# A state-space stage reordered: evictions and a cast ahead of the norm's root, the silu of z at the head of the next group, projection steps and first operations moved

**Profile.** The page is one execution under the profiler, slowest core; times in us unless marked ns, Lnnn a source line. Parts: engine busy times, 40 slices in busy tenths (PEclk is TensorE's granted clock), DMA queues, the critical chain, the costliest instruction groups (busy, mean ns, idle before and its releaser), DMA issues. The chain is left out here.

```text
span 3542.7 us, 48233 instructions
## 1 busy us (share of the span) xinstructions
PE 3289.7 (93%) x18404; PEld 2867.9 (81%) x18404; DVE 2542.8 (72%) x4360; ACT 1617.8 (46%) x2671; POOL 555.1 (16%) x365
## 2 busy tenths in 40 slices
PE   7997998997999988999998998999997999999997
PEld 3877987775889877787875886899896888999996
DVE  2646886254877876887885435699995887888886
ACT  3434342325555544665565323333664444444444
POOL 0211010000433320000000000455100111222220
PEclk9998999998999989999999999999999999999999
DMA  5101010342111111111113234334467998999994
GB/s 217 43 24 54 31 37 19 119 168 95 48 49 48 48 26 60 49 57 53 52 53 114 88 120 196 126 130 149 144 217 286 362 352 334 351 358 351 347 358 153
DMA packets 152468, 521.20 MB, mean 147 GB/s; under 512 B 19136, under 2 KB 66096, under 8 KB 132400
## 3 DMA queue, kind: packets, MB, share of 16 engines
q1 hardware_dynamic: 133808, 383.90, 30.6%
q0 software_dynamic: 18432, 134.23, 10.2%
HBM read 474.01 MB, written 44.06 MB: 146 GB/s over the span
## 5 line engine op out<-in xcount | busy, mean ns | idle before, releaser
L366 PE MATMUL ps<-hT_high,ring_twin 128*128 128x384 f32 (+1 forms) x1768 | 691.7, 391 | 70.7 <-DVE ring_twin L3273 32.7
L368 PE MATMUL ps<-hT_high,ring_twin 128*128 128x384 f32 (+1 forms) x1768 | 649.1, 367 | 0.0
L367 PE MATMUL ps<-hT_low,ring_twin 128*128 128x384 f32 (+1 forms) x1696 | 620.4, 366 | 0.0
L366 PEld LDWEIGHTS ps<-hT_high,ring_twin 128*128 128x128 f32 x1768 | 343.7, 194 | 127.0 <-DVE ring_twin L3273 38.2
L368 PEld LDWEIGHTS ps<-hT_high,ring_twin 128*128 128x128 f32 x1768 | 341.9, 193 | 31.7
L367 PEld LDWEIGHTS ps<-hT_low,ring_twin 128*128 128x128 f32 x1696 | 330.1, 195 | 28.8 <-issue 2.9
L366 PE MATMUL ps<-ex_vh,ex_al 128*128 128x512 f32 x768 | 300.9, 392 | 19.4 <-DVE ex_al L2812 19.4
L2331 POOL TENSOR_TENSOR pr_wl<-pr_w,pr_wh 128x1024 fp32r<-128x1024 f32 x58 | 147.3, 2541 | 1019.4 <-ACT pr_wh L2390 1019.4
L367 PE MATMUL ps<-ex_vl,ex_ah 128*128 128x512 f32 x768 | 301.4, 392 | 0.0
L368 PE MATMUL ps<-ex_vh,ex_ah 128*128 128x512 f32 x768 | 301.3, 392 | 0.0
L2667 POOL DMA_INDIRECT ex_uv<-in_peer_uv,rows_at x128 | 175.6, 1372 | 801.2 <-DVE ex_acc L2771 561.4
(11 more groups left out here) (610 smaller groups left out, 7602.1 us busy)
## 6 DMA issues: line engine op xcount, KB each, us to landing
ex_v<-in_peer_uv SPq DMA_DIRECT2D x128, 512.0 KB
pr_w<-in_peer_u SPq DMA_DIRECT2D x64, 512.0 KB, 3.9
ex_u<-in_peer_u SPq DMA_DIRECT2D x64, 512.0 KB, 7.5
ring<-in_w_in_ma SPq DMA_DIRECT2D x48, 512.0 KB, 3.3
gates_by_expert<-sg_gbuf SPq DMA_DIRECT2D x6, 4096.0 KB, 15.0
ex_g<-gates_by_expert SPq DMA_DIRECT2D x32, 768.0 KB, 9.0
ring<-in_w_in_hg SPq DMA_DIRECT2D x40, 512.0 KB, 3.3
ring<-in_w_merge SPq DMA_DIRECT2D x36, 512.0 KB, 3.7
```

The source lines that it names most:

```text
L366: pe.matmul(out, a[1], b[0], start=start, stop=False)
L367: pe.matmul(out, a[0], b[1], start=False, stop=False)
L368: return pe.matmul(out, a[0], b[0], start=False, stop=stop)
```

**Timings so far.**

| what | value |
|---|---|
| median of 3 runs | 3543.44 us (3541.41 to 3543.52) |
| span of the profiled execution | 3542.7 us |
| the stage in that span | from about 1323 to 1919 us |
| TensorE busy, whole span | 3289.7 us (93%) |
| VectorE busy, whole span | 2542.8 us (72%) |
| ScalarE busy, whole span | 1617.8 us (46%) |
| TensorE busy, 1319.5 to 1389.7 us | 54.12 of 70.20 us, granted clock 0.85 |
| TensorE busy, 1455 to 1521 us | 61.28 of 66.00 us, granted clock 1.00 |

**Computes.**

```python
xb = jax.nn.silu(centred_dwconv(xb, w, bias, rows))              # x heads, B; C alike
loga = (dt * a)
lcum = jnp.cumsum(lc, axis=-1)
lmat = jnp.exp(jnp.where(causal, lcum[..., :, None] - lcum[..., None, :], -jnp.inf))
cb = jnp.einsum('btgn,bsgn->bgts', cc, bc)
y_intra = jnp.einsum('bgts,bgjts,bsgjp->btgjp', cb, lmat, xg)
y_inter = jnp.einsum('btgn,bgjpn,bgjt->btgjp', cc, hg, jnp.exp(lcum))
hs = jnp.exp(llast) * hs + jnp.einsum('bsgn,bgjs,bsgjp->bgjpn', bc, dec_out, xg)
...
y = y_f + _flip(y_b) + xh * lw['ma_d'][:, None]
yz = (y * jax.nn.silu(z)).reshape(b, t, MA_GROUPS, MA_INNER // MA_GROUPS)
yz = rms_norm(yz, 1.0) * lw['ma_norm_w']
```

**Change tried.** The lists of four engines in the stage are reordered; no matmul and no activation is added. The eight copies of `loga` go from GpSimd to VectorE. In the loop, `evict(m)`, `evict(m + 1)` and `high(n + B)` stand before `rstd(g - 1)`; the silu of z of group g moves from step 5 of the group to the opening of group g + 1 (in the last group it stays), and its wait from `skipped` to `multiplied`; three projection steps now stand between the transposes of X0 and X1; `low(n + Z0)` stands before the product of step 5 instead of behind it. At the start, eight projection steps come before the first sums, and `ends(0)`, the first two silus, the subtractions and the first convolution change places.

```diff
-        SLOT = (8, 8, 8, 7, 6, 5, 3, 3)
+        SLOT = (6, 8, 8, 7, 6, 5, 4, 4)
-            @block.gpsimd
-            def _(pool):
-                for g in range(G):
-                    ins = pool.tensor_copy(la[:, g], loga[:, C0:NC, :, J * g:J * g + J])
-                ins.then_inc(la_ready, 1)
 ...  TensorE, start
+                fill(8)
                 sums(0)
-                fill(56)
-                for src in range(2):
-                    for half in range(2):
-                        turned(0, src, half)
+                fill(44)
+                for half in range(2):
+                    turned(0, 0, half)
+                fill(4)
+                for half in range(2):
+                    turned(0, 1, half)
 ...  TensorE, end of a group
                         sums(g + 1)
                         fill(4)
-                        for src in range(2):
-                            for half in range(2):
-                                turned(g + 1, src, half)
-                        fill(4)
+                        for half in range(2):
+                            turned(g + 1, 0, half)
+                        fill(3)
+                        for half in range(2):
+                            turned(g + 1, 1, half)
+                        fill(1)
 ...  ScalarE, start
-                ends(0)
                 evict(0)
                 evict(1)
                 high(2)
                 evict(2)
+                ends(0)
                 evict(3)
                 high(3)
+                act.preload_act_table_set("silu_and_others")
+                opened(0, X0)
                 evict(4)
                 evict(5)
                 high(4)
+                opened(0, X1)
                 evict(6)
                 high(5)
-                act.preload_act_table_set("silu_and_others")
-                opened(0, X0)
-                opened(0, X1)
 ...  ScalarE, a group
                     opened(g, C)
+                    if g > 0:
+                        opened_z(g - 1)
                     act.preload_act_table_set("natural_log_exp_and_others")
 ...
                         exponents(g, s)
+                        if s == 0 and not last:
+                            evict(m)
+                            evict(m + 1)
+                            high(n + B)
                         if s == 0 and g > 0:
                             rstd(g - 1)
                         if not last:
-                            if s == 0:
-                                evict(m)
-                                high(n + B)
-                            if s == 1:
-                                evict(m + 1)
 ...
                                 opened(g + 1, X1)
-                            opened_z(g)
+                            else:
+                                opened_z(g)
 ...  VectorE: the wait for zs_ready goes from skipped(g) to multiplied(g)
+                low(0)
+                low(1)
+                for g in range(G):
+                    ins = dve.tensor_copy(la[:, g], loga[:, C0:NC, :, J * g:J * g + J])
+                ins.then_inc(la_ready, 1)
                 link(dve.tensor_tensor(sel[:], k.ident[:, 0:32], k.ident[:, 64:96], ALU.add))
                 link(dve.tensor_tensor(sel[:], sel[:], k.ident[:, 96:128], ALU.add))
+                low(2)
                 dve.wait_ge(const_in, 48)
+                conv(0, X0)
                 sums(0)
                 split(0)
                 weights(0)
-                for n in range(3):
-                    low(n)
-                conv(0, X0)
 ...  VectorE, a group
+                        if not last and s == 5:
+                            low(n + Z0)
                         attended(g, s)
-                        if not last and s in (1, 3, 5, 7):
-                            low(n + (B, C, Z0, Z1)[(1, 3, 5, 7).index(s)])
+                        if not last and s in (1, 3, 7):
+                            low(n + (B, C, Z1)[(1, 3, 7).index(s)])
```

More of the change, by code:

```diff
@@ L3950, in skipped @@
                     dve.wait_ge(y_done, 2 * NXC * (g + 1))
-                    dve.wait_ge(zs_ready, g + 1)
                     if g > 0:
@@ L3959, in multiplied @@
                     dve.wait_ge(y_read, 2 * g + 2)
+                    dve.wait_ge(zs_ready, g + 1)
                     rm = lambda a: a.rearrange("p (r w) -> p r w", w=GRID_W)
```

**Predicted.** TensorE was taken to bound the stage, so that only its waits could go: 33 behind the start - 9 of new wait + 11 at the start = 35 us, less 3.5, giving 3512 us, range 3501 to 3530.

**Effect.**

| what | before | after |
|---|---|---|
| median | 3542.43 us (3540.83 to 3543.52, 4 runs) | 3500.68 us (3499.31 to 3506.60, 4 runs) |
| span of the profiled execution | 3542.7 us | 3504.8 us |
| root of the first norm to root of the last, in the traces | 457.6 us | 430.9 us |

The profiled execution after was the slowest of its four; in its stage alone 41.2 us are gone, and some 3 us were lost behind the stage, for which no cause is shown.

The account below looks back on a forecast made before the run.

Parts of the forecast that it names:

- TensorE runs a steady group at full granted clock, so only its waits can be had: In the stage: TensorE is busy some 93% of a steady group at full granted clock; only its listed waits can go.
- The evictions ahead of the root free the banks in time: Before the norm's root: two evictions free the banks while TensorE still adds states, against 11.4 us of waits behind the start.
- The silu of z at a group's opening, with TensorE there three steps sooner, brings a new wait of 1.3 us in each of seven groups, 9 us: Group's opening: 1.04 us of silu stand before Z1's eviction and the copy of B's transpose; 9 us come back.
- The copy between the transposes is covered by three projection steps, 8.0 us: Between the transposes: three steps cover the copy, whose waits were counted at 8.0 us behind the stage's start.
- The start gives 11 us, 5 for the earlier first lots and 6.0 for the second silu: Stage's start: eight steps ahead of the sums give 5 us; B's convolution no longer waiting for the second silu, 6.0.
- 3.5 us off because waits only shrink: Whole stage: 3.5 us taken off the summed gain of 35 us for waits that shrink but do not vanish.
- 33 had been counted: Behind the start: of 37.4 us of waits (15.4 scores, 11.4 eviction, 2.6 weight, 8.0 copy) about 4 stay, leaving 33.

**Why the prediction was wrong in size.**

The change made the kernel faster by 41.8 us, 3542.4 to 3500.7; 31 were forecast and the range ended at 3501. The direction held, and so did the main mechanism: TensorE bounds the stage, and most of the gain is its waits for ScalarE and VectorE. In the profiled traces the stage became 41.2 us shorter: 32.9 us are idle time of TensorE, where 31.5 had been forecast, and 8.3 us are the same matmuls done in less time, for which the forecast had no term. The largest single part is the order of evictions, cast and root: put back alone, it costs 18.6 us.

- *TensorE runs a steady group at full granted clock, so only its waits can be had.* This step failed. It was read from one group. In three of the six groups of the trace before that have the wait of 1.90 us for an eviction, the granted clock fell soon behind it to the lower of its two levels (1.2 GHz); a 384-column matmul then started every 0.32 us instead of every 0.17, and the group took 71.2 instead of 69.65 us. Removing the wait removed the falls, 4.7 us in the trace. With the order put back and the wait filled with matmuls of constants, the falls stayed away and the kernel took 3512.0 instead of 3519.3 us. The Trainium skill, page "TensorE: Matmul & The Clock Gate", section "Part 1: The HAM clock gate", says that the gate's watch runs free of the program; the traces agree in so far as the same wait was followed by a fall in the third to fifth group of one execution and in the first, third and sixth of another.
- *The evictions ahead of the root free the banks in time.* Right: the wait of 1.90 us went in six groups, and the root waited 0.29 us for its input, so it did not come late for the cast ahead of it.
- *The silu of z at a group's opening, with TensorE there three steps sooner, brings a new wait of 1.3 us in each of seven groups, 9 us.* The wait came where it was said, but mis-sized: 0.7 us in six groups for Z1, and in the last group a wait for B that grew from 0.7 to 2.7 us, 6.3 us in all. The 0.7 us need both causes, as they went when either was undone. The growth in the last group is due to the three steps alone: it stayed with the silu and the rest of the score steps as before, and went with the transposes put together again.
- *The copy between the transposes is covered by three projection steps, 8.0 us.* In the seven groups that it was meant for the wait went, 6.5 us. The other 1.5 us stood at the start and grew to 2.2, so the forecast counted them in the wrong place. Of the 0.9 us of each group, 0.7 came back as the wait for Z1, since TensorE now comes three steps sooner. With the transposes together again a group took 65.66 us against 65.59. Here the split alone was worth next to nothing: what it gave stood in the forecast as a gain, and what it cost inside the new wait of the step before.
- *The start gives 11 us, 5 for the earlier first lots and 6.0 for the second silu.* It gave 12.4 us in the trace, 13.6 by undoing it alone. Only 9.6 us of the 12.4 are waits. The other 2.8 us are the same 190 matmuls done in less time, with a mean granted clock of 0.92 instead of 0.81; the matmuls that ran at the lower clock behind the 6.0 us wait are part of it. The count had only the waits.
- *3.5 us off because waits only shrink.* About right: the waits aimed at behind the start fell by 29.4 us where 33 had been counted. 0.25 us stayed at the score products of each of seven groups, and the 1.5 us of the start had been counted here.

Behind the start 28.8 us went, where 33 - 9 - 3.5 = 20.5 had been forecast. TensorE was busy 5.5 us less there, of which the three falls are 4.7; what the other 0.8 us come from is not shown. Its idle time fell by 23.3 us, 2.8 more than forecast, and the smaller new wait is 2.7 of that. That the waits came out so near the forecast is in part luck: the start's were over-counted by 1.4 us and the new wait by 2.7.

**What to carry to other kernels.**

Price a wait of TensorE by what its matmuls take behind it as well: compare the granted clock and the spacing of equal matmuls in several rounds of a loop, not in one. On an engine that works its list in order, put what frees a buffer for the bounding engine ahead of what that engine delivers late. And when two waits hang on the same chain, undo the cures together as well as singly: here one cure looked worthless alone (0.07 us a group) and was worth 0.96 us without the other.

**What the runs showed of the hardware.**

A wait of 1.90 us, behind a norm of 1.88 us of fp32 matmuls, was enough for the granted clock to fall, in three of six groups, at 1.57 us a time. The length of one wait does not settle it: the other three were followed by no fall, nor was a wait of 2.20 us at the start of the kernel after. Filling the wait of 1.90 us with 1.89 us of useless matmuls made the kernel 7.3 us faster. After the wait of 0.7 us that the change left, the clock stayed at 1.00 in the trace. Eight copies of 128 x 32 fp32 took 0.78 us together on VectorE; on GpSimd they took 1.2 us and began only 3 us into the stage, so that TensorE had waited 2.69 us for them.
